# Loading the mixed values of the linear-attention scan from SyncE's queue instead of ScalarE's

## The chip, the cores and the metric

The kernel runs on one core of one Trainium2 chip. The metric is the device time of one execution, in microseconds (us); a comparison takes the median of several.

## The reference, cut to what matters

One layer of a diffusion backbone over 4096 grid tokens and 256 prompt tokens, width 1024. The input is RMS-normalised, modulated and multiplied by one input weight; four mixers read slices of the result (neighbourhood attention with 512 context keys, a gated short convolution, a Fourier mixing, and a gated linear attention that scans the tokens in both directions), and one output weight merges them. The changed code belongs to the linear attention, whose core per direction is:

```python
def gla_dir(q, k, v, log_a, s0):
    ...
    cum = jnp.cumsum(gc, axis=3)
    total = cum[:, :, :, -1:]
    q_dec = qc * jnp.exp(cum)
    k_inv = kc * jnp.exp(-cum)
    k_end = kc * jnp.exp(total - cum)
    att = jnp.where(causal, jnp.einsum('bhntk,bhnsk->bhnts', q_dec, k_inv), 0.0)
    o_intra = jnp.einsum('bhnts,bhnsv->bhntv', att, vc)
    upd = jnp.einsum('bhnsk,bhnsv->bhnkv', k_end, vc)
    decay = jnp.exp(total[:, :, :, 0])
    ...                       # state: s = decay * s + upd, chunk by chunk of 64 tokens
    o_inter = jnp.einsum('bhntk,bhnkv->bhntv', q_dec, s_start)
    return (o_intra + o_inter).reshape(b, h, s, DV), s_fin
```

Four heads of width 64; the attention beside it (4 heads of width 64) takes, for each grid row of 64 tokens, the keys of a window of 8 rows and 512 context keys.

## The kernel before, in words

The kernel has six stages, one after the other: modulation, two passes of the input projection, `attention_scan_stage`, the Fourier stage and the output stage. The stages leave their results in device memory. The change lies in `attention_scan_stage` alone.

That stage walks over 68 rows of 64 tokens (64 of the grid, 4 of the prompt). One turn of the loop does one row of attention and one step of the scan: a tile of 128 tokens of one direction `d`, with `d` = 0 at even rows and 1 at odd ones, so that both directions are through their 34 tiles when the rows are. Rows 4 to 57 are one hardware loop of 27 turns with two rows each, and rows 0 to 3 and 58 to 67 are written out. Each engine has its own program, and semaphores order them.

TensorE, in row r: `turn` for p = 0 (the exponentials of head pair 0 transposed, lines 1162 and 1167), `d_scores` (the scan's products, lines 1196 and 1204), `scores` of row r + 1 for p = 0 (lines 1142 to 1144), `values` for p = 0 (line 1183), then `turn`, `scores`, `d_out` (the scan's output, line 1213) and `values` for p = 1. `d_scores` waits until all 11 loads of its tile have landed: they count on one semaphore, `t_in[d]`. `values` needs `p_t`, half of which VectorE copies from PSUM (line 1329) and half ScalarE (line 1105).

VectorE, in row r: sums and `p_t`, masking of the scan's scores, state updates, the maxima of row r + 1, the copy of the scan's output, the normalised attention output `o_sb` (line 1343), and at the end `low_q` for row r + 2 (line 1247).

ScalarE, in row r: `p_t` and the exponentials of row r + 1 for both p, `high_q` for row r + 2 (line 1074), `store_out` (line 1099, it waits for the copy of the scan's output), then a wait for `o_mm` and `load_mixed_values` of the next tile of this direction (line 1082).

SyncE, in row r: half of the queries of row r + 2 (line 914), the wait for `o_mm` of row r - 1 and `load_tile` for the tile that row r + 1 uses (lines 923 to 928, seven DMAs), the other half of the queries, a wait until `o_sb` of row r is complete, the window of values of row r + 2 (line 938) and the store of `o_sb` (line 981).

`mix_r[d]` is the right operand of `d_out`. Half of its partitions for each head is the state, written by GpSimd; the other half is the values of the tile, 64 partitions by two heads by 64 numbers, brought by four DMAs of 32 KB. Those four are `load_mixed_values`.

Of the kernel before, what the change touches and what calls it, by code (L numbers as in the profile page):

```python
# [24 lines left out]
P = 128  # L25
# [9 lines left out]
HD = 64  # L35
# [13 lines left out]
P1_QK, P1_V, P1_G, P1_VD, P1_GD, P1_W = 0, 512, 768, 1024, 1280, 1536  # L49
# [23 lines left out]
def ahead(eng, *values):  # L73

    for v in values:
        if not isinstance(v, int):
            eng.compute_val(v)
# [740 lines left out]
def attention_scan_stage(nc, io, keep):  # L818
# [16 lines left out]
    DIRS = range(2)  # L835
    STEPS = N_TOK // P
# [4 lines left out]
    with stage(nc) as (ctx, new_sem):  # L841
# [39 lines left out]
        mix_r = both("mix_r", [P, 2, NH, HD])  # L881
# [7 lines left out]
        S = [{n: sem(f"{n}{d}") for n in names} for d in DIRS]  # L889
        t_in = [sem(f"t_in{d}") for d in DIRS]  # L890
# [3 lines left out]
        def before(d, i):  # L894

            return (0, i) if d else (1, i - 1)

        def piece(c):

            return c * PIECE, PIECE if c < N_GRID // PIECE else N_PROMPT  # L900

        def tile_of(d, i):
            if isinstance(i, int) and i >= GRID_T:
                return i if d == 0 else GRID_T + STEPS - 1 - i
            return i if d == 0 else GRID_T - 1 - i

        @block.sync
        def _(sp):
            for d in DIRS:
                sp.dma_start(s_at[d][:, :, :], io["state_gla"][0, 0, d].rearrange("(p h) k v -> (h k) p v", p=2)).then_inc(st_in, 16)  # L910

            def load_q(r, p):
                for h in range(2):
                    sp.dma_start(q2[h * HD:(h + 1) * HD, p, h * HD:(h + 1) * HD],
                                 io["qkt"][p, h * HD:(h + 1) * HD, bass.ds(r * GRID_W, GRID_W)]).then_inc(q_in[p], 16)

            def load_tile(d, i):
                tile = tile_of(d, i)
                tok = tile * P
                turned = lambda name: io[name][d, :, :, bass.ds(tok, P)].rearrange("p k t -> k p t")  # L920
                for h in range(2):
                    half = slice(h * HD, h * HD + HD)
                    sp.dma_start(mix_l[d][half, h::2, :], turned("qd")[half]).then_inc(t_in[d], 16)
                sp.dma_start(kd_t[d][:, :, :], turned("ki")).then_inc(t_in[d], 16)
                sp.dma_start(v_tok[d][:, :], io["p1"][bass.ds(tok, P), P1_VD:P1_GD]).then_inc(t_in[d], 16)
                sp.dma_start(dec[d][:, :], io["dec"][bass.ds(tile, 1), :, 4 * d:4 * d + 4].rearrange("a k n -> (a k) n")).then_inc(t_in[d], 16)
                for c in range(2):
                    sp.dma_start(ke[d][c * C:(c + 1) * C, c, :], io["ke"][bass.ds(tok + c * C, C), d * W_GRP:(d + 1) * W_GRP]).then_inc(t_in[d], 16)

            def load_keys(c):  # L930
                a, n = piece(c)
                for p in range(2):
                    if c:
                        sp.wait_ge(k_lo_done, 2 * c + p - 1)
                    sp.dma_start(k_raw[p][:, 0:n], io["qkt"][2 + p, :, a:a + n]).then_inc(k_in[p], 16)

            def load_values(r, rs, s):
                sp.dma_start(v_win[s][:, :, :], io["p1"][bass.ds(rs * GRID_W, W), P1_V:P1_G].rearrange("(m p) c -> p m c", p=P)).then_inc(v_in[s], 16)

            sp.wait_ge(q_zero, 1)  # L940
            for p in range(2):
                load_q(0, p)
            load_keys(0)
            flat = io["toep"].rearrange("n q x -> n (q x)")[:, GRID_W - 1:GRID_W - 1 + GRID_W * (P - 1)]
            skew = flat.rearrange("n (q x) -> q n x", x=P - 1)[:, :, 0:GRID_W]
            for h in range(NH):
                sp.dma_start(bias[(h % 2) * 64:(h % 2) * 64 + 64, h // 2], skew[:, h * NDR:(h + 1) * NDR, :]).then_inc(bias_in, 16)
            for s in range(2):
                load_values(s, 0, s)
            sp.wait_ge(consts, 2)  # L950
            for d in DIRS:
                load_tile(d, 0)

            for p in range(2):
                sp.wait_ge(q_lo_done, p + 1)
                load_q(1, p)
            sp.sem_inc(o_sent, 16)
            for r, rs, nxt, _, d, i in attention_rows(sp):
                pd, pi = before(d, i)
                ahead(sp, 2 * r + 3, 2 * r + 4, (r + 2) * GRID_W * 4, r * GRID_W * 4, (r - 2) * (GRID_W * P1_W * 4), pi + 1, tile_of(pd, pi + 1) * (P * P1_W * 4), tile_of(pd, pi + 1) * (P * 4),  # L960
                      tile_of(pd, pi + 1) * (P * 8 * 4), tile_of(pd, pi + 1) * (P * 2 * W_GRP * 4))
                more = not isinstance(r, int) or r + 2 < N_TOK // GRID_W
                if more:
                    sp.wait_ge(q_lo_done, 2 * r + 3)
                    load_q(r + 2, 0)
                if isinstance(r, int) and r < 4:
                    load_keys(r + 1)
                if not isinstance(r, int) or 1 <= r <= 2 * STEPS - 2:
                    sp.wait_ge(S[pd]["o_mm"], pi + 1)
                    load_tile(pd, pi + 1)  # L970
                if more:
                    sp.wait_ge(q_lo_done, 2 * r + 4)
                    load_q(r + 2, 1)
                sp.wait_ge(o_done, 4 * r + 8)
                if not isinstance(r, int):
                    load_values(r + 2, r + 2 - WIN_H // 2, d)
                elif r + 2 < ROWS:
                    load_values(r + 2, min(max(r + 2 - WIN_H // 2, 0), ROWS - WIN_H), d)
                if isinstance(r, int) and r == 3:
                    sp.dma_start(vp[:, :, :], io["p1"][N_GRID:N_TOK, P1_V:P1_G].rearrange("(m p) c -> p m c", p=P)).then_inc(vp_in, 16)  # L980
                sp.dma_start(io["ya"][bass.ds(r, 1)].rearrange("a t p d -> (a t) p d"), o_sb[:, :, :]).then_inc(o_sent, 16)

            for name, c0 in (("new_cache_k", W_GRP), ("new_cache_v", P1_V)):
                sp.dma_start(io[name].rearrange("a l h s d -> (a l h) s d"),
                             io["p1"][N_GRID:N_TOK, c0:c0 + W_GRP].rearrange("s (h d) -> h s d", h=NH)).then_inc(cache_out, 16)

            sp.wait_ge(o_sent, 16 * (N_TOK // GRID_W + 1))
            sp.wait_ge(cache_out, 32)
# [54 lines left out]
        def _(act):  # L1043
# [26 lines left out]
            def high_q(r, p):  # L1070
                act.wait_ge(q_in[p], 32 * r + 32)
                if not isinstance(r, int) or r:
                    act.wait_ge(s_done, 2 * r + p - 1)
                act.activation(q_hi[:, p, :], q2[:, p, :], ACT.Copy).then_inc(q_hi_done, 1)

            def load_mixed_values(d, i):
                tok = tile_of(d, i) * P
                for h in range(2):
                    other = slice((1 - h) * HD, (1 - h) * HD + HD)
                    values = io["p1"][bass.ds(tok, P), P1_VD:P1_GD].rearrange("(c s) (p h v) -> h s c p v", c=2, h=2, v=HD)[h]  # L1080
                    for c in range(2):
                        act.dma_start(mix_r[d][other, c, h::2, :], values[:, c]).then_inc(t_in[d], 16)

            for d in DIRS:
                load_mixed_values(d, 0)
            act.wait_ge(ckt_mm, 1)
            for p in range(2):
                act.activation(ck_hi[:, p, :], ps_t[p][:, :], ACT.Copy).then_inc(ckt_hi, 1)
# [12 lines left out]
            for r, rs, nxt, nrs, d, i in attention_rows(act):  # L1101
                for p in range(2):
                    if rs is not None:
                        act.wait_ge(t_done, 4 * r + 2 * p + 2)
                        act.activation(p_t[p][:, W:], ps_t[1][:, :], ACT.Copy).then_inc(t1_sb, 1)  # L1105
                    if nxt is not None:
                        exps(r + 1, nrs, p)
                if not isinstance(r, int) or r + 2 < N_TOK // GRID_W:
                    for p in range(2):
                        high_q(r + 2, p)  # L1110
                if isinstance(r, int) and r < 4:
                    high_keys(r + 1)
                store_out(d, i)
                if not isinstance(r, int) or r <= 2 * STEPS - 3:
                    act.wait_ge(S[d]["o_mm"], i + 1)
                    load_mixed_values(d, i + 1)
            for d in DIRS:
                act.wait_ge(S[d]["o_sent"], 16 * (STEPS + 1))
                act.wait_ge(S[d]["new_done"], 2 * STEPS + 2)
# [677 lines left out]
```

## Time and profile before

| | us |
|---|---|
| median of 3 runs | 3015.76 |
| lowest and highest | 3011.58, 3018.81 |
| the profiled execution's own time | 3015.76 |
| its span in the profile | 3014.1 |
| busy in the span: TensorE matmuls | 2664.2 (88%) |
| VectorE | 1427.7 (47%) |
| ScalarE | 962.8 (32%) |
| GpSimd | 660.3 (22%) |

The profiled execution's own time is the median itself, and it is 1.7 us above the span, so a difference read in the span can be set against the median directly. Times in the profile count from the start of the span. The stage of the change lies between about 1637 and 2425 us. PE is TensorE, PEld its weight loads, DVE VectorE, ACT ScalarE, POOL GpSimd; a "q" behind the name is that engine's sequencer, where DMAs are issued. An engine's idle time behind a name is put down to what came last before it went on; "issue" stands for a time in which it waited for no other engine.

### The profile page before, as it was taken

How to read it: one execution, taken by the hardware profiler on the slowest of the kernel's cores; microseconds unless marked ns; L12 is line 12 of the kernel's file. 1: busy time of each engine (PE TensorE's matmuls, PEld its weight loads, DVE VectorE, ACT ScalarE, POOL GpSimd, SP SyncE). 2: the span in 40 equal slices, each digit the busy share in tenths (PEclk: the TensorE clock that was granted, in tenths of full speed). 3: DMA queues.
4: the chain of work that ended last, by engine and by line, in shares of the span. 5: the costliest groups of instructions: out<-in, count | busy, mean ns of one | idle time of the engine just before them, and what ended most of it. 6: DMA issues, size and time to landing. Idle time of an engine off the chain costs nothing. (4 is left out here: it accounts for less than half of the span.)

```text
span 3014.1 us, 57335 instructions
## 1 busy us (share of the span) xinstructions
PE 2664.2 (88%) x19044; PEld 2148.5 (71%) x19044; DVE 1427.7 (47%) x3369; ACT 962.8 (32%) x1968; POOL 660.3 (22%) x1034
## 2 busy tenths in 40 slices
PE   3899999999999699999996788888888855599999
PEld 0788888888888488888885666766776622488887
DVE  2433333333333433333332777777777721555664
ACT  1444444444444422222221443434343311111110
POOL 2223333323333100000001111111111100344442
PEclk7899999999999799999998899999999978799999
DMA  7423333323332522222223444444444478766664
GB/s 278 154 96 108 112 115 112 110 97 106 112 115 77 185 91 90 99 104 90 91 99 103 134 132 130 124 132 133 124 128 133 122 243 223 222 205 208 209 205 141
DMA packets 394400, 413.95 MB, mean 137 GB/s; under 512 B 114270, under 2 KB 334718, under 8 KB 390756
## 3 DMA queue, kind: packets, MB, share of 16 engines
q1 hardware_dynamic: 332004, 359.72, 38.5%
q10 hardware_dynamic: 61152, 49.93, 5.1%
q0 software_dynamic: 1184, 3.53, 0.4%
q8 instruction: 35, 0.57, 0.1%
q14 instruction: 25, 0.20, 0.0%
HBM read 282.07 MB, written 131.48 MB: 137 GB/s over the span
## 5 line engine op out<-in xcount | busy, mean ns | idle before, releaser
L236 PE MATMUL p_ps_m<-p_w_hi,p_h_hi 128*128 128x512 f32 x1904 | 771.7, 405 | 19.5 <-DVE p_h_lo L727 19.5
L237 PE MATMUL p_ps_m<-p_w_lo,p_h_hi 128*128 128x512 f32 x1904 | 751.5, 395 | 0.0
L238 PE MATMUL p_ps_m<-p_w_hi,p_h_lo 128*128 128x512 f32 x1904 | 749.6, 394 | 0.0
L236 PEld LDWEIGHTS p_ps_m<-p_w_hi,p_h_hi 128*128 128x128 f32 x1904 | 359.7, 189 | 98.7 <-issue 20.2
L238 PEld LDWEIGHTS p_ps_m<-p_w_hi,p_h_lo 128*128 128x128 f32 x1904 | 359.3, 189 | 80.7
L237 PEld LDWEIGHTS p_ps_m<-p_w_lo,p_h_hi 128*128 128x128 f32 x1904 | 359.9, 189 | 72.8
L236 PE MATMUL o_ps_y<-o_w_hi,o_y_hi 128*128 128x512 f32 x544 | 217.7, 400 | 11.6 <-DVE o_y_lo L1702 9.7
L238 PE MATMUL o_ps_y<-o_w_hi,o_y_lo 128*128 128x512 f32 x544 | 217.9, 401 | 0.0
L237 PE MATMUL o_ps_y<-o_w_lo,o_y_hi 128*128 128x512 f32 x544 | 216.1, 397 | 0.0
L1036 POOL TENSOR_TENSOR a_mix_r<-a_s_mid,a_one 64x128 f32<-64x128 f32 x136 | 61.3, 451 | 624.8 <-DVE a_s_mid L1303 619.7
L1183 PE MATMUL a_ps_ou<-a_cv,a_p_t 128*64 128x64 f32 x2048 | 85.9, 226 | 107.2 <-ACT a_p_t L1105 99.6
L718 DVE TENSOR_TENSOR p_xt<-p_xt,p_ps_r 128x1024 f32<-128x1024 f32 x68 | 82.7, 1216 | 187.2 <-PE p_ps_r L629 187.2
L1183 PEld LDWEIGHTS a_ps_ou<-a_cv,a_p_t 128*64 128x64 f32 x2048 | 73.2, 139 | 132.6 <-issue 123.7
L1060 ACT ACTIVATE a_s_sb<-a_s_sb,a_neg_m 128x512 f32<-128x512 f32 x128 | 92.5, 723 | 234.1 <-DVE a_neg_m L1279 234.1
L721 DVE TENSOR_SCALAR p_xt<-p_xt,mod 128x128 f32<-128x128 f32 x544 | 145.9, 342 | 2.5
L1105 ACT ACTIVATE a_p_t<-a_ps_t 128x512 f32<-128x512 f32 x128 | 76.0, 594 | 201.1 <-issue 168.6
L502 POOL TENSOR_TENSOR p_la<-p_la,p_cum 128x512 f32<-128x512 f32 x34 | 43.8, 1287 | 426.8 <-ACT p_cum L539 426.8
L462 POOL TENSOR_TENSOR p_ve<-p_ss,p_eps 128x1 f32<-128x1 f32 x68 | 12.7, 186 | 565.1 <-ACT p_xr L526 565.1
L727 DVE TENSOR_TENSOR p_h_lo<-p_xt,p_h_hi 128x1024 fp32r<-128x1024 f32 x68 | 83.3, 1225 | 98.7 <-ACT p_h_hi L531 98.7
L236 PEld LDWEIGHTS o_ps_y<-o_w_hi,o_y_hi 128*128 128x128 f32 x544 | 103.3, 190 | 35.5 <-issue 12.2
L237 PEld LDWEIGHTS o_ps_y<-o_w_lo,o_y_hi 128*128 128x128 f32 x544 | 102.9, 189 | 24.9
L238 PEld LDWEIGHTS o_ps_y<-o_w_hi,o_y_lo 128*128 128x128 f32 x544 | 103.0, 189 | 24.1
(211 smaller groups left out, 4643.2 us busy)
## 6 DMA issues: line engine op xcount, KB each, us to landing
p_xr<-in_x_sample SPq DMA_DIRECT2D x64, 512.0 KB, 4.5
p_xt<-in_x_sample_t SPq DMA_DIRECT2D x64, 512.0 KB, 5.3
a_v_win<-s_p SPq DMA_DIRECT2D x64, 512.0 KB, 4.2
s_p<-p_rows SPq DMA_DIRECT2D x34, 768.0 KB, 3.6
o_x<-in_x_sample SPq DMA_DIRECT2D x32, 512.0 KB, 4.5
out_y_sample<-o_y ACTq DMA_DIRECT2D x32, 512.0 KB, 3.0
o_u<-s_conv_u SPq DMA_DIRECT2D x102, 128.0 KB, 3.1
m_wm<-in_w_mod SPq DMA_DIRECT2D x8, 1536.0 KB, 15.8
```

What stands on the lines that cost most here:

```text
L236: pe.matmul(out, left_hi(k), right_hi(k), start=(k == 0), stop=False)
L237: pe.matmul(out, left_hi(k), right_lo(k), start=False, stop=False)
L238: last = pe.matmul(out, left_lo(k), right_hi(k), start=False, stop=(k == K8 - 1))
L462: pool.tensor_tensor(ve[s][:, :], ss[s][:, :], eps[:, 0:1], ALU.add).then_inc(ve_done, 1)
L502: pool.tensor_tensor(la[:, :, :], la[:, :, :], cum[:, :, :], ALU.subtract).then_inc(la_done, 1)
L718: dve.tensor_tensor(xt[s][:, :, :], xt[s][:, :, :], ps_r[:, s, :].unsqueeze(1).broadcast_to([P, K8, P]), ALU.mult).then_inc(normed, 1)
L721: last = dve.tensor_scalar(xt[s][:, k, :], xt[s][:, k, :], keep["mod"][:, 1, k, j:j + 1], keep["mod"][:, 0, k, j:j + 1], ALU.mult, ALU.add)
L727: dve.tensor_tensor(h_lo[s][:, :, :], xt[s][:, :, :], h_hi[s][:, :, :], ALU.subtract).then_inc(lo_done, 1)
L1036: pool.tensor_tensor(mix_r[d][half, c, h::2, :], src[half, :, :], one[half, :, :], ALU.mult).then_inc(S[d]["kept"], 1)
L1060: act.activation(s_sb[p][:, 0:W], s_sb[p][:, 0:W], ACT.Exp, bias=neg_m[:, p:p + 1], accum_out=sums[:, p, 0:1])
L1105: act.activation(p_t[p][:, W:], ps_t[1][:, :], ACT.Copy).then_inc(t1_sb, 1)
L1183: last = pe.matmul(ps_o[p][rows, h * HD:(h + 1) * HD], p_t[p][:, m * P + h * GRID_W:m * P + (h + 1) * GRID_W], v[:, (2 * p + h) * HD:(2 * ...
```

## The change

The four DMAs of `load_mixed_values` leave ScalarE's program and are issued from SyncE's, at the end of `load_tile`. They count on the same semaphore as before. ScalarE's wait for `o_mm` goes with them; SyncE's wait for `o_mm` ahead of `load_tile` was there already. For the first tiles the eight DMAs (four for each direction) go from the start of ScalarE's program to SyncE's first two `load_tile`.

```diff
             def load_tile(d, i):
...
                 for c in range(2):
                     sp.dma_start(ke[d][c * C:(c + 1) * C, c, :], io["ke"][bass.ds(tok + c * C, C), d * W_GRP:(d + 1) * W_GRP]).then_inc(t_in[d], 16)
+                for h in range(2):
+                    other = slice((1 - h) * HD, (1 - h) * HD + HD)
+                    values = io["p1"][bass.ds(tok, P), P1_VD:P1_GD].rearrange("(c s) (p h v) -> h s c p v", c=2, h=2, v=HD)[h]
+                    for c in range(2):
+                        sp.dma_start(mix_r[d][other, c, h::2, :], values[:, c]).then_inc(t_in[d], 16)
...
-            def load_mixed_values(d, i):
-                tok = tile_of(d, i) * P
-                for h in range(2):
-                    other = slice((1 - h) * HD, (1 - h) * HD + HD)
-                    values = io["p1"][bass.ds(tok, P), P1_VD:P1_GD].rearrange("(c s) (p h v) -> h s c p v", c=2, h=2, v=HD)[h]
-                    for c in range(2):
-                        act.dma_start(mix_r[d][other, c, h::2, :], values[:, c]).then_inc(t_in[d], 16)
-
-            for d in DIRS:
-                load_mixed_values(d, 0)
             act.wait_ge(ckt_mm, 1)
...
                 store_out(d, i)
-                if not isinstance(r, int) or r <= 2 * STEPS - 3:
-                    act.wait_ge(S[d]["o_mm"], i + 1)
-                    load_mixed_values(d, i + 1)
```

## Rows read from the trace of the kernel before

**Rows 1.** Busy time and granted clock of the rows in the loop.

```profile
core 0: us, PE busy (x) PEld busy (x) DVE busy (x) ACT busy (x) POOL busy (x), PEclk, DMA share, GB/s
1720.00:2318.00 598.00, 505.85 (x7464) 416.94 (x7465) 445.84 (x1437) 238.83 (x638) 95.84 (x212) 0.95 0.47 129
```

**Rows 2.** Waits of the engines, 1720 to 2318 us: us in total, times, longest.

```profile
ACT a_p_t L1105 <- issue: 149.6, 52, 3.9
...
PE a_ps_ou L1183 <- ACT a_p_t L1105: 87.8, 52, 2.7
```

**Rows 3.** Waits of SyncE's sequencer in the same stretch.

```profile
SPq L938 <- DVE a_o_sb L1343: 112.3, 53, 4.4
```

**Rows 4.** Timeline, one row and a line of the next: start, duration, instruction, [idle before].

```profile
1800.40 0.60 PE L1167 MATMUL a_ps_t<-ident,a_s_sb 128*128 128x128 f32 x4
...
1800.93 0.69 PE L1196 MATMUL a_ps_x<-a_v_tok,a_ke 128*64 128x64 f32 x16
...
1801.32 0.64 ACTq L1082 DMA_DIRECT2D a_mix_r<-s_p  x1
...
1802.13 2.23 ACTq L1082 DMA_DIRECT2D a_mix_r<-s_p  x3
...
1804.47 0.60 ACT L1105 ACTIVATE a_p_t<-a_ps_t 128x512 f32<-128x512 f32 x1 [2.46 <-issue]
...
1805.21 0.69 PE L1183 MATMUL a_ps_ou<-a_cv,a_p_t 128*64 128x64 f32 x16 [1.28 <-ACT a_p_t L1105]
...
1816.33 0.69 PE L1183 MATMUL a_ps_ou<-a_cv,a_p_t 128*64 128x64 f32 x16 [2.06 <-ACT a_p_t L1105]
```

**Rows 5.** Timeline of SyncE's issues in the same row.

```profile
1802.62 1.17 SPq L914 DMA_DIRECT2D a_q<-s_qkt  x2
1803.98 1.44 SPq L923 DMA_DIRECT2D a_mix_l<-s_qd  x2
1805.52 0.54 SPq L924 DMA_DIRECT2D a_kd_t<-s_ki  x1
1806.27 0.33 SPq L925 DMA_DIRECT2D a_v_tok<-s_p  x1
...
1807.30 1.22 SPq L928 DMA_DIRECT2D a_ke<-s_ke  x2
1808.70 1.12 SPq L914 DMA_DIRECT2D a_q<-s_qkt  x2
1811.47 0.39 SPq L938 DMA_DIRECT2D a_v_win<-s_p  x1
...
1813.18 1.30 SPq L914 DMA_DIRECT2D a_q<-s_qkt  x2
```

**Rows 6.** SyncE's first issue in three rows: row 4, the one after 1813.18, row 58.

```profile
1720.71 1.34 SPq L914 DMA_DIRECT2D a_q<-s_qkt  x2
...
1825.57 1.17 SPq L914 DMA_DIRECT2D a_q<-s_qkt  x2
...
2327.28 1.20 SPq L914 DMA_DIRECT2D a_q<-s_qkt  x2
```

**Rows 7.** Busy time and clock of two microseconds; columns as in the first group.

```profile
1818.00:1820.00 2.00, 2.00 (x10) 1.90 (x9) 1.39 (x5) 0.68 (x3) 0.00 (x0) 0.50 0.39 110
```

**Rows 8.** The tile mix_r, 1700 to 2000 us: ns least/median/most of an issue, then landing.

```profile
L1082 ACTq DMA_DIRECT2D a_mix_r<-s_p x104: 606/620/758, 1705.5 to 1994.1; - x104
...
DMA to landing us min/median/max: 2.3/3.3/4.2
```

**Rows 9.** Timeline of ScalarE at the start of the stage.

```profile
1648.85 5.52 ACTq L1082 DMA_DIRECT2D a_mix_r<-s_p  x8
1654.41 1.08 ACT L1088 ACTIVATE a_ck_hi<-a_ps_t 128x512 fp32r<-128x512 f32 x2 [21.79 <-issue]
```

**Rows 10.** SyncE's issues between rows 64 and 65, written out.

```profile
2397.87 1.82 SPq L914 DMA_DIRECT2D a_q<-s_qkt  x2
2399.73 0.58 SPq L981 DMA_DIRECT2D s_ya<-a_o_sb  x1
```

## The prediction

> **What bounds the kernel now.** The page's busy shares say little here, since the change touches one stage; I first cut that stage's loop out with the table of stretches. TensorE is busy 506 of 598 us there, VectorE 446, ScalarE 239 [rows 1]. No engine is full: the stage runs on a ring of waits, and what a moved DMA is worth is read from the two sequencers that issue DMAs.
>
> The second view is the list of waits of the engines. ScalarE's `p_t` was held 149.6 us by "issue", and TensorE's `values` waited 87.8 us in 52 rows for that `p_t`, 1.7 us a row [rows 2]. The timeline of one row shows why. The transposes that `p_t` reads end at 1801.00. ScalarE's sequencer issues the four DMAs of line 1082 from 1801.32 to 1804.36, and `p_t` starts at 1804.47. TensorE starts `values` at 1805.21, after 1.28 us of idle time behind `p_t` [rows 4]. So the four issues do stand on the path today, on ScalarE.
>
> The third view is the same list for SyncE's own sequencer, the fourth its timeline. In a row SyncE issues 13 DMAs. From the first query load at 1802.62 to the end of the second at 1809.82 it issues without a stop, then it waits until 1811.47 for `o_sb`, then come window, store and the next row at 1813.18 [rows 5]. This wait is its only one in the loop: 112.3 us in 53 rows, 2.12 us a row [rows 3]. Rows 4 to 57 take 2327.28 - 1720.71 = 606.57 us, or 11.23 us each [rows 6]. SyncE is thus occupied for 11.23 - 2.12 = 9.11 us of a row. The one row gives the same: 7.20 for the unbroken part, one gap of 0.19 and 1.71 from the window's issue to the next start, together 9.10 [rows 5]. I take 9.10. This is the reader's main point: SyncE looks idle in a table of busy time, because issues aren't counted there, and has only about 2.2 us left in a row of 11.23.
>
> **The change, part by part.**
>
> *What ScalarE loses.* Four issues a row. The wait for `o_mm` removed with them costs nothing today: `store_out` just ahead already waited for a copy that itself comes after `o_mm`. Without the issues `p_t` can start up to 2.46 us earlier and `values` as soon as the scores are done: TensorE's path gets up to 1.28 us shorter in this row, 2.06 in the next [rows 4], 1.7 in the mean. That gain counts only if nothing else keeps the row long.
>
> *What SyncE gets.* The same four issues. On ScalarE one takes 0.620 us (median) and lands 3.3 us after its start [rows 8]. SyncE's nearest by form is line 923, also 64 partitions by two pieces: two in 1.44 us with one gap between, so about 0.62 each, and the gap is the 0.19 us between 1803.79 and 1803.98 [rows 5]. I price one at 0.62 + 0.19 = 0.81 us, four at 3.24. The bounds are the other rows of SyncE: line 928 (64 partitions, one piece) at 1.22 for two, 0.70 with the gap, and line 925 (128 partitions) at 0.33 + 0.19 = 0.52. The form decides for 0.81. Nothing hides this beyond SyncE's wait.
>
> *The sum of a loop row.* 9.10 + 3.24 = 12.34 us of SyncE's own work. It waits for nothing in that sum, so no other engine can shorten it. Against 11.23 that is +1.11 us a row, and 54 rows give +60 us. ScalarE's gain is then worth nothing, as TensorE, shortened or not, waits for SyncE.
>
> The Trainium skill (DMA: Bandwidth & Descriptors, Issuing engines are not separate DMA queues) says that issuing on several engines only saves the sequencer's time to initiate, "which is usually small relative to the DMA itself". It speaks against my sum, since a small time would vanish in SyncE's wait. The trace does not bear "small" out here: 3.0 us for four issues beside a landing of 3.3 us [rows 4, 8]. The same page of the Trainium skill (Anatomy of one DMA) puts a sequencer's dispatch at about 50 ns; an estimate from it has SyncE's row grow by 0.2 us and the change gain.
>
> *What is late next.* The tile of row r + 1 is complete only when the last mixed values land. Counted from SyncE's start S of row r: the last `ke` issue ends at S + 5.90, the fourth new one starts at S + 8.5, and lands 3.3 later, at S + 11.8 (with the bounds 2.3 and 4.2 of the landings [rows 8], S + 10.8 to S + 12.7). Before, `d_scores` at 1800.93 led SyncE's start at 1802.62 by 1.7 us [rows 4, 5]; now it follows the landing, only 0.5 us ahead of the next start. TensorE's own row is at most 10.56 - 1.28 = 9.28 us, so it idles 12.34 - 9.28 = 3.1 us a row there. From `d_scores` (1800.93) to the window's issue (1811.47) is 10.54 us, or 9.26 without the 1.28 us on ScalarE, and 1.71 more lead to the next start of SyncE [rows 4, 5]. That chain over two rows is 11.8 + 9.26 + 1.71 = 22.8, 11.4 a row: below 12.34, so it does not decide. Behind the new issues stand the second query load, the window and the store. The last query issue starts at about S + 9.9 and, landing in 2.3 to 3.3 us like `mix_r`, is there by S + 12.2 to S + 13.2. ScalarE's `high_q` and VectorE's `low_q` follow it, both in front of the next row's work on their engines. This chain starts within a microsecond or so of the one above, has the same way to `o_sb` from there, and is hidden with it. The window is used two rows later.
>
> *Start of the stage.* ScalarE spends 5.52 us on eight issues, and its first work starts 0.04 us behind them [rows 9]. Without them it starts earlier by up to 5.5 us; SyncE's first query load for row 1 comes 8 × 0.66 = 5.3 us later. I take -4 us (bounds 0 and -5.5).
>
> *Rows written out.* There the gap between issues is 0.04 us [rows 10], so four cost 2.64. In rows 0 to 3 and 58 to 63 this meets a wait of about 2.1: +0.5 each, +5 us for the ten. From row 64 on SyncE has no wait left (1.82 + 2397.87 = 2399.69, the next issue at 2399.73 [rows 10]): three loads of a tile remain at +2.64, and the last landing is later by 3.3 - 2.3 = 1.0, if `ke` lands like the fastest of `mix_r` [rows 8], an estimate: +9 us.
>
> Total: 60 - 4 + 5 + 9 = +70 us. The profiled execution's time, 3015.76, is the median of the runs, so the forecast is about 3086 us.
>
> **The rivals.**
>
> *The clock joins in.* Some rows run at the lower level: at 1818 to 1820 us the granted clock is 0.50, 1.2 GHz [rows 7], after TensorE had stood idle for 2.06 us until 1816.33 [rows 4], and this row of SyncE took 1825.57 - 1813.18 = 12.39 us against 10.56 for the one before [rows 5, 6], 1.8 more. With 3.1 us of idle time a row it may come in nearly every row. Then the two-row chain is 22.8 + 1.8 = 24.6, 12.3 a row, level with SyncE's sum. If landings go to 4.2 as well, and ScalarE's 1.28 us isn't regained, it is 24.6 + 0.9 + 1.28 = 26.8, or 13.4. Near the far end, at 13.1, the loop costs +101 us and all +111: 3127 us. For it: the new idle time stands in one piece. Against: a lower clock fills that idle time first. Chance 0.20.
>
> *A cheaper issue.* At the 0.70 of line 928 a row is 11.90: +36, with some +5 for start and end 3057 us. Chance 0.12. At the 0.52 of line 925 it is 11.18: -3, which the rows at the end give back: no change. Chance 0.04.
>
> *Faster.* SyncE's four issues cost little, and ScalarE's relief decides. The point is 0.53 us an issue in the loop, (11.23 - 9.10) / 4; below it rows get shorter. At 0.33, the duration of line 925 with no gap, a row is 10.42 us: -44 us, start and end cancel, and it is 2972 us. TensorE's path, 1.7 us a row shorter in the mean, allows it. Against it is every issue of SyncE over 64 partitions [rows 5]. Chance 0.08. The rule of the Trainium skill quoted above (DMA: Bandwidth & Descriptors) would come out here.
>
> *How the numbers follow.* My own case has 0.56. The predicted time is its time, 3086. The range leaves out the faster and the unchanged case and the far side of the clock's: 3050 to 3127 us. Within 0.2% (6 us) is about what a measurement of this kernel can't tell from no change. Faster 0.08, same 0.04, slower 0.88.
>
> **What the changed profile would show.** SyncE's list of waits has lost the wait for `o_sb` or nearly so; its loop rows are 12.3 us apart, all alike, where they were 10.56 and 12.39; the four issues of `mix_r` take 0.62 us each there. ScalarE's `p_t` is no longer behind "issue". TensorE waits for a DMA ahead of line 1196, about 3 us a row. The prediction is wrong if the issue on SyncE costs under 0.53 us, if SyncE still waits for `o_sb`, or if rows go far past 12.3 us with the clock near 0.7 in the loop.

## The result, and the profile after

The change makes the kernel slower: 3088.38 us (median of 4 runs, 3085.36 to 3091.01) against 3013.67 us of the kernel before (median of 4 runs with those beside it), a ratio of 1.0245, 95% interval 1.0226 to 1.0264. The forecast was 3086 us. The two profiled executions have spans of 3014.1 and 3089.4 us, so the profile has 75.3 us to explain, where the medians differ by 74.7.

The stretch of the loop, to be set beside [rows 1], with the same columns. After the change rows 4 to 57 last from 1722.58 to 2393.60 us.

```profile
1720.00:2390.00 670.00, 543.46 (x7567) 439.22 (x7568) 454.44 (x1460) 245.43 (x647) 97.85 (x216) 0.91 0.42 117
```

VectorE and ScalarE do what they did (454 and 245 us busy, against 446 and 239), in 670 us instead of 598. The waits of SyncE's sequencer, which answer to [rows 3] (here 1720 to 2400 us):

```profile
SPq L914 <- DVE a_q_lo L1239: 11.5, 27, 0.6
SPq L943 <- DVE a_o_sb L1335: 2.2, 1, 2.2
```

The wait for `o_sb`, 112.3 us before, is gone but for one row; line 943 is the old line 938. The new entry, 0.43 us in every second row, turned out below to be no wait. SyncE's timeline of one row, which answers to [rows 5]:

```profile
1812.09 1.19 SPq L914 DMA_DIRECT2D a_q<-s_qkt  x2
1813.47 1.43 SPq L923 DMA_DIRECT2D a_mix_l<-s_qd  x2
...
1816.89 1.25 SPq L928 DMA_DIRECT2D a_ke<-s_ke  x2
1818.24 3.00 SPq L933 DMA_DIRECT2D a_mix_r<-s_p  x4
1821.42 1.17 SPq L914 DMA_DIRECT2D a_q<-s_qkt  x2
1822.90 0.39 SPq L943 DMA_DIRECT2D a_v_win<-s_p  x1
1823.46 0.37 SPq L986 DMA_DIRECT2D s_ya<-a_o_sb  x1
1824.72 1.21 SPq L914 DMA_DIRECT2D a_q<-s_qkt  x2
```

There is no opening left: from 1812.09 to 1822.59 each issue follows within some 0.2 us of the last, the window's load comes 0.31 us later, and the next row after 1.82 us more. The row takes 12.63 us; its neighbour, from 1799.95 in the same timeline, 12.14; and so on in turn through the loop, where before it was 10.5 to 13.0. The mean over the 54 rows is (2393.60 - 1722.58) / 54 = 12.43 us against 11.23.

An issue of `mix_r` in SyncE's program costs what it cost in ScalarE's, but it lands sooner (1700 to 2000 us, beside [rows 8]):

```profile
L933 SPq DMA_DIRECT2D a_mix_r<-s_p x96: 598/614/631, 1700.8 to 1994.0; - x96
...
DMA to landing us min/median/max: 2.0/2.2/3.0
```

The waits of the engines, beside [rows 2], 1720 to 2390 us:

```profile
ACT a_q_hi L1079 <- DMA a_q<-s_qkt: 119.5, 53, 3.8
...
PE a_ps_x L1188 <- DMA a_mix_r<-s_p: 106.0, 52, 3.7
ACT a_p_t L1100 <- issue: 27.1, 53, 0.7
```

ScalarE's `p_t` has 27.1 us behind "issue" where it had 149.6, and TensorE's wait for it (87.8 us) is off the list. In its place TensorE waits 2.0 us a row for the tile at `d_scores`, and ScalarE 2.3 us a row for the second query load. Who waits for whom has changed; that neither wait sets the row's length is what the experiments have to show.

The rows before are of two kinds, and the mean of 11.23 us hides it. These are two neighbours of the kernel before, by SyncE's first issues [rows 5, 6], with the columns of [rows 1]:

```profile
1802.62:1813.18 10.56, 9.25 (x142) 7.59 (x141) 8.36 (x27) 4.44 (x12) 1.80 (x4) 1.00 0.50 127
1813.18:1825.57 12.39, 10.28 (x140) 8.57 (x139) 8.40 (x28) 4.56 (x12) 1.80 (x4) 0.86 0.42 123
```

So read, 34 of the 48 rows between 1740 and 2290 us have a granted clock of 1.00 and take 10.51 to 11.08 us, 10.68 in the mean; the other 14 have 0.86 or 0.87, ran in part at 1.2 GHz, and take 12.38 to 13.00, 12.53 in the mean. The change has no such split: its 43 rows there are all 12.12 to 12.15 or 12.62 to 12.64 us, at clocks from 0.82 to 1.00.

Where the 75.3 us are, by SyncE's store of `o_sb` in rows 0, 3, 57 and 66, and the first issue of the stage behind:

| stretch | before | after | difference | forecast |
|---|---|---|---|---|
| up to row 0's store | 1680.81 | 1676.52 | -4.3 | -4 |
| rows 1 to 3 | 38.82 | 44.97 | +6.2 | +2 |
| rows 4 to 57 | 607.07 | 671.53 | +64.5 | +60 |
| rows 58 to 66 | 87.39 | 94.89 | +7.5 | +12 with the next |
| from there to the next stage | 17.85 | 21.16 | +3.3 | |
| the stages behind | 582.2 | 580.3 | -1.8 | 0 |

### The profile page after: what moved, and what is told of

Its sections match the earlier page's. It is cut to its first block and busy times, and to the rows that moved or that the text cites. A ratio compares the mean times of both kernels' runs of the same rounds, so it can differ in the third digit from the quotient of the medians.

```text
span 3089.4 us, 57252 instructions
## 1 busy us (share of the span) xinstructions
PE 2706.7 (88%) x19044; PEld 2171.3 (70%) x19044; DVE 1429.6 (46%) x3369; ACT 966.3 (31%) x1968; POOL 659.8 (21%) x1034
## 5 line engine op out<-in xcount | busy, mean ns | idle before, releaser
L236 PE MATMUL o_ps_y<-o_w_hi,o_y_hi 128*128 128x512 f32 x544 | 217.5, 400 | 11.6 <-DVE o_y_lo L1694 9.7
L1188 PE MATMUL a_ps_x<-a_v_tok,a_ke 128*64 128x64 f32 x1088 | 52.5, 245 | 125.0 <-DMA a_mix_r<-s_p 124.9
L1188 PEld LDWEIGHTS a_ps_x<-a_v_tok,a_ke 128*64 128x64 f32 x1088 | 43.9, 153 | 140.0 <-issue 118.1
L1239 DVE TENSOR_TENSOR a_q_lo<-a_q,a_q_hi 128x128 fp32r<-128x128 f32 x136 | 39.5, 292 | 205.0 <-ACT a_q_hi L1079 204.8
```

The source lines that it names most:

```text
L236: pe.matmul(out, left_hi(k), right_hi(k), start=(k == 0), stop=False)
L1188: last = pe.matmul(ps_u[64 * (h % 2):64 * (h % 2) + 64, c, h // 2, :], ke[d][:, c, h * HD:(h + 1) * HD], v_tok[d][:, h * HD:(h + 1) * HD], ...
L1239: dve.tensor_tensor(q_lo[:, p, :], q2[:, p, :], q_hi[:, p, :], ALU.subtract).then_inc(q_lo_done, 1)
```

## The experiments

Each ran beside the kernel before on the same chip. "Row" is the mean over rows 4 to 57, read like the table above, from store to store.

| run | median us | ratio to before, 95% | row us |
|---|---|---|---|
| before | 3013.67 to 3017.91 | 1 | 11.24 |
| the change | 3088.38 | 1.0245 [1.0226, 1.0264] | 12.44 |
| four spare loads on SyncE | 3165.81 | 1.0482 [1.0465, 1.0500] | 13.66 |
| no issues in the rows | 2932.58 | 0.9713 [0.9697, 0.9730] | 9.85 |
| two and two | 3001.16 | 0.9942 [0.9925, 0.9958] | 10.88 |
| own wait | 3088.99 | 1.0233 [1.0216, 1.0250] | 12.43 |
| spare loads behind the queries | 3108.12 | 1.0295 [1.0270, 1.0321] | 12.70 |
| on GpSimd | 2931.08 | 0.9715 [0.9693, 0.9738] | 9.85 |
| merged queries | 3045.91 | 1.0095 [1.0071, 1.0118] | 11.71 |
| two and two, merged queries | 2958.99 | 0.9808 [0.9784, 0.9831] | 10.30 |
| merged queries, own wait | 3011.76 | 0.9979 [0.9968, 0.9990] | 11.25 |
| queries first | 3092.72 | 1.0253 [1.0233, 1.0274] | 12.52 |

### Is it SyncE's issue time, or the late landing?

**Own wait.** The change, with the mixed values on another semaphore that only `d_out` waits for.

```diff
-    LOADS = 11
+    LOADS = 7
...
-                        sp.dma_start(mix_r[d][other, c, h::2, :], values[:, c]).then_inc(t_in[d], 16)
+                        sp.dma_start(mix_r[d][other, c, h::2, :], values[:, c]).then_inc(r_in[d], 16)
...
             def d_out(d, i):
+                pe.wait_ge(r_in[d], 64 * (i + 1))
```

> The change, with the mixed values on a semaphore of their own that TensorE waits for only at d_out, some 7 us later than d_scores; d_scores waits for the seven other loads. Issue theory: SyncE's row stays 12.2 to 12.4 us, about 3085 us. Landing theory: d_scores comes some 3 us earlier and the loss is gone, about 3015 us or less.

3088.99 us, 12.43 us a row: nothing changed. TensorE's wait moved from `d_scores` to `values`. So the wait for the mixed values at `d_scores` is not what makes the row long in the change.

**Four spare loads on SyncE.** The kernel before, ScalarE's issues untouched:

```diff
             def load_tile(d, i):
...
+                if not (isinstance(i, int) and i == 0):
+                    sp.wait_ge(spare_in[d], 64 * i)
+                for h in range(2):
...
+                    for c in range(2):
+                        sp.dma_start(spare[d][other, c, h::2, :], values[:, c]).then_inc(spare_in[d], 16)
```

> The kernel before, with four more loads a row on SyncE: copies of the mixed values into a spare tile that nobody reads and nobody waits for, behind load_tile. ScalarE keeps its own four. Issue theory (SyncE's sequencer is full): a row is 9.10 + 3.2 = 12.3 us, about 3088 us, as with the change itself. Landing theory (the tile is complete too late): no engine waits for these loads and ke is issued as early as before, so about 3014 us.

3165.81 us, 13.66 us a row. Loads that no engine's work needs lengthen the kernel by 4.8%, so the late landing of the mixed values can't be the cause here. But the issue theory missed as well, by 78 us. SyncE's rows alternate between 12.71 us and some 14.6, and in the long ones it does wait. Its own waits, then TensorE's for `p_t`, 1740 to 2280 us:

```profile
SPq L947 <- DVE a_o_sb L1354: 44.0, 19, 2.4
```

```profile
PE a_ps_ou L1194 <- ACT a_p_t L1116: 135.0, 40, 5.9
```

TensorE waits 3.4 us a row for `p_t`, twice as long as before. A long row, from the timeline:

```profile
1807.84 0.31 ACT L1085 ACTIVATE a_q_hi<-a_q 128x128 fp32r<-128x128 f32 x1 [2.64 <-DMA a_q<-s_qkt]
...
1808.71 2.99 ACTq L1093 DMA_DIRECT2D a_mix_r<-s_p  x4
...
1812.18 0.60 ACT L1116 ACTIVATE a_p_t<-a_ps_t 128x512 f32<-128x512 f32 x1 [4.03 <-issue]
...
1812.92 1.12 PE L1194 MATMUL a_ps_ou<-a_cv,a_p_t 128*64 128x64 f32 x16 [5.59 <-ACT a_p_t L1116]
```

ScalarE's program has this order: `high_q` (late, since the second query load is 3.2 us later), `store_out`, the four issues, `p_t`. Before, most of the issues' 3 us lay beside TensorE's products, which then idled 1.28 us [rows 4]; behind a late `high_q` all of it lies in TensorE's idle time of 5.59 us. And the clock joins in: the products at 1812.92 take 1.12 us where those of [rows 4] take 0.69. All 20 long rows (14.36 to 14.64 us) have a granted clock of 0.76 or 0.77, all 20 short ones 1.00. How much of the 1.8 us between them is the wait and how much the clock, no run separates.

**Spare loads behind the queries.** The same four loads, issued after the second query load.

```diff
                     load_q(r + 2, 1)
+                if not isinstance(r, int) or 1 <= r <= 2 * STEPS - 2:
+                    load_spare(pd, pi + 1)
                 sp.wait_ge(o_done, 4 * r + 8)
```

> As the run with four spare loads a row on SyncE (3166 us, 13.6 us a row), but issued behind the second query load instead of ahead of it. If SyncE's sum alone counted, the place would not matter, and the excess of that run over 12.3 us a row would stay: 3166 us. If the excess is the second query load, which is 3.2 us late there and has ScalarE's high_q, its four issues and p_t behind it, it goes away: SyncE's sum of 12.3 us a row is left, about 3090 us.

3108.12 us: 58 of the 78 us go, and SyncE has no wait left in the stretch. So the late query load, with ScalarE's issues and the low clock behind it, was most of the excess. Of the other 20 us, 6 are at the stage's start, where ScalarE keeps its eight issues (row 0's store is at 1682.77, in the change at 1676.52), and 14 in rows 4 to 57. There some issues of SyncE take longer, so the window's load (1740 to 2280 us; least, median, most ns):

```profile
L950 SPq DMA_DIRECT2D a_v_win<-s_p x42: 387/457/596, 1750.3 to 2270.1; - x42
```

In the change it is 387 throughout, and the store of `o_sb` goes from 0.37 to 0.50 us in the mean: together 0.2 of the 0.3 us a row. ScalarE's four issues fall beside them, but this alone is not the reason: in the kernel before, 24 window loads lie beside such issues too, and none took longer than 0.39 us. The cause stays open.

### What the issues cost on ScalarE

**No issues in the rows.** The kernel before without the four loads; only the first tile of each direction is loaded.

```diff
-                if not isinstance(r, int) or r <= 2 * STEPS - 3:
-                    act.wait_ge(S[d]["o_mm"], i + 1)
-                    load_mixed_values(d, i + 1)
```

> The kernel before without the four loads of mixed values in the rows (only the first tile of each direction is loaded, so the scan's output is computed from old values; everything else is done). It prices the issues on ScalarE. If they stood on the path there, rows lose 1.3 to 2 us of TensorE's wait for p_t, SyncE's 9.10 us being below that: about 9.5 us a row, 2925 to 2945 us. If they were hidden: 3014 us.

2932.58 us, 9.85 us a row: four issues on ScalarE cost 1.4 us a row, though they take 3. About 0.9 of it is seen at the same clock (9.78 us between 1740 and 2290 us, against the 10.68 of the full-clock rows before); the rest is that the long rows at the low clock are gone. SyncE still waits for `o_sb`, 40.1 us in 55 rows, so it isn't the bound here.

**Two and two.** `h = 0` on SyncE, `h = 1` on ScalarE.

```diff
+                values = io["p1"][bass.ds(tok, P), P1_VD:P1_GD].rearrange("(c s) (p h v) -> h s c p v", c=2, h=2, v=HD)[0]
+                for c in range(2):
+                    sp.dma_start(mix_r[d][HD:2 * HD, c, 0::2, :], values[:, c]).then_inc(t_in[d], 16)
...
-                for h in range(2):
+                for h in (1,):
```

> Half of the change: two of the four issues on SyncE, two left on ScalarE. Issue theory: SyncE needs 9.10 + 1.6 = 10.7 us a row, less than the 11.23 of before, and ScalarE's relief of about 1.6 us counts until SyncE's sum is reached: 10.7 us a row, about 2985 us, faster than before. A theory of a cost in proportion (each load on SyncE is late by itself) gives half the loss, about 3050 us.

3001.16 us, 10.88 us a row: faster than before, by 0.6%, and 16 us short of the forecast. In proportion it would have been 3050. Half of the change gains and the whole loses, since two issues (1.6 us) fit into SyncE's wait of 2.1 us and four do not. Its loop rows are 10.56 and 11.05 us in turn, 10.81; the sum had 10.7. That is 0.1 us more than the full-clock rows before, so at the same clock nothing is gained; the gain is that 49 of 50 rows now run at a granted clock of 1.00 and the rows of 12.5 us are gone. TensorE's longest wait for `p_t` is 1.7 us here, where it was 2.7.

### Taking other issues from SyncE

**Merged queries.** The change, with two query DMAs a row instead of four.

```diff
+            def load_both(r):
+                for h in range(2):
+                    sp.dma_start(q2[h * HD:(h + 1) * HD, :, h * HD:(h + 1) * HD],
+                                 io["qkt"][0:2, h * HD:(h + 1) * HD, bass.ds(r * GRID_W, GRID_W)].rearrange("p k t -> k p t")).then_inc(q_in[0], 16)
...
-                    sp.wait_ge(q_lo_done, 2 * r + 3)
-                    load_q(r + 2, 0)
+                    sp.wait_ge(q_lo_done, 2 * r + 4)
+                    load_both(r + 2)
...
-                    sp.wait_ge(q_lo_done, 2 * r + 4)
-                    load_q(r + 2, 1)
```

> The change, with the queries of both head pairs loaded by two DMAs a row instead of four, ahead of load_tile. Issue theory: SyncE's 12.2 us lose the second pair, 1.17 + 0.19, and the merged pair costs about 0.3 us more: some 11.1 us a row, 3010 to 3025 us. If the place of the mixed values on SyncE's queue is what hurts, and not its load, the time stays near 3088 us.

3045.91 us: 42 us less than the change, 21 us above the top of the estimate. SyncE's rows without a wait are 10.98 and 11.39 us, 11.2 in the mean where the sum had 11.1, but others are 11.6 to 12.8, with a wait:

```profile
SPq L948 <- DVE a_o_sb L1335: 20.8, 19, 1.8
```

**Merged queries, own wait.** The two edits together.

> The change with merged queries (3046 us, 11.7 us a row, of which SyncE waits 0.4 to 0.5 for o_sb) and the mixed values on their own semaphore, awaited at d_out. With SyncE's own work down to 11.2 us a row the late landing should be what fills the rest: if so, d_scores comes earlier, SyncE's wait for o_sb goes and a row is 11.2 us, 3020 us. If something else fills it: 3046 us.

```diff
-    LOADS = 11
+    LOADS = 7
...
+                pe.wait_ge(r_in[d], 64 * (i + 1))
...
+                    load_both(r + 2)
```

3011.76 us (10 runs), 11.25 us a row. The wait for `o_sb` is gone, and all rows in the loop's middle are 10.98 or 11.39 us. So the late landing is a second bound, which lies between 11.2 and 12.4 us a row: hidden in the change, seen as soon as SyncE's own work is shorter. The clock has a part in it: the granted clock of 1740 to 2280 us is 0.93 without and 0.97 with the own wait, and without it the rows above 11.5 us are all among those that ran in part at the lower level.

**Two and two, merged queries.**

> Two issues of mixed values on SyncE, two on ScalarE, and the queries merged as in the run before. Issue theory: SyncE needs about 9.5 us a row and ScalarE has 1.5 us of issues ahead of p_t, of which TensorE sees at most 0.5: 9.9 to 10.4 us a row, 2940 to 2970 us.

```diff
+                    load_both(r + 2)
...
+                    sp.dma_start(mix_r[d][HD:2 * HD, c, 0::2, :], values[:, c]).then_inc(t_in[d], 16)
...
+                    act.dma_start(mix_r[d][0:HD, c, 1::2, :], values[:, c]).then_inc(t_in[d], 16)
```

2958.99 us, 10.30 us a row, as estimated and 1.9% faster than before. From 1740 to 2280 us SyncE waits for `o_sb` again, 35.4 us in 53 rows, and the granted clock is 1.00.

**Queries first.** The change, with the second query load ahead of `load_tile`.

```diff
+                if more:
+                    sp.wait_ge(q_lo_done, 2 * r + 4)
+                    load_q(r + 2, 1)
                 if not isinstance(r, int) or 1 <= r <= 2 * STEPS - 2:
                     sp.wait_ge(S[pd]["o_mm"], pi + 1)
                     load_tile(pd, pi + 1)
-                if more:
-                    sp.wait_ge(q_lo_done, 2 * r + 4)
-                    load_q(r + 2, 1)
```

> The change with both halves of the queries issued ahead of load_tile, the same number of issues. In the change SyncE waits 0.43 us in every second row for low_q, which follows the second query load. Issue theory: that wait goes, SyncE's own 12.2 us a row are left, about 3077 us. The tile then lands 1.3 us later; if landings set the row together with the low clock, it is slower than the change, 3100 us or more.

3092.72 us, neither of the two numbers. ScalarE no longer waits for a query load, yet SyncE's rows are still 12.12 and 12.6 to 12.8 us in turn, with a few of 13.0 to 13.9; SyncE waits for `o_sb` in six of them, 6.4 us in all. SyncE's timeline from the window's load to the next row:

```profile
1817.09 0.39 SPq L943 DMA_DIRECT2D a_v_win<-s_p  x1
1817.66 0.45 SPq L986 DMA_DIRECT2D s_ya<-a_o_sb  x1
1818.99 2.55 SPq L914 DMA_DIRECT2D a_q<-s_qkt  x4
```

From window to next start is 1.90 us in the second of the loop's two rows, as long as the 1.82 of the change, and no wait for `low_q` is listed any more. So the 0.43 us that the profile put down to `low_q` were the sequencer's own work at the branch back (1.42 us in the other rows). The gap behind the store says the same: 0.48 and 0.88 us in turn in the change, 0.46 and 0.88 with the spare loads behind the queries, where no wait is listed, and 0.47 and 0.78 in the kernel before. The change's row is SyncE's own work altogether.

### A version that beats both

**On GpSimd.** The four issues in GpSimd's program, between the two copies of the state, on their own semaphore.

```diff
             for r, _, _, _, d, i in attention_rows(pool):
+                pd, pi = before(d, i)
+                ahead(pool, pi + 1, tile_of(pd, pi + 1) * (P * P1_W * 4))
+                fetch = not isinstance(r, int) or 1 <= r <= 2 * STEPS - 2
+                if fetch:
+                    pool.wait_ge(S[pd]["o_mm"], pi + 1)
                 keep_state(d, i, 0)
+                if fetch:
+                    load_mixed_values(pd, pi + 1)
                 keep_state(d, i, 1)
```

> The four loads of mixed values issued by GpSimd between its two copies of a row, on a semaphore of their own that d_out waits for. Issue theory: neither SyncE (9.10 us a row) nor ScalarE carries them, so the row is near that without any issues, 9.8 us: 2930 to 2950 us. GpSimd idles about 9 us a row, so it can take some 2 us an issue. If its issues cost more than that, or land late, rows grow again: above 3000 us.

2931.08 us, 2.85% faster than before and as fast as the kernel without those issues. Issues and landing of `mix_r`, and the stretch of the loop:

```profile
L1045 POOL DMA_DIRECT2D a_mix_r<-s_p x220: 585/592/633, 1747.1 to 2276.9; - x110
...
DMA to landing us min/median/max: 2.0/3.1/4.9
```

```profile
1720.00:2240.00 520.00, 489.26 (x7425) 393.22 (x7426) 438.88 (x1432) 236.77 (x636) 218.76 (x424) 1.00 0.55 146
```

An issue costs GpSimd 0.59 us, hardly less than the others; but GpSimd idled some 9 us a row before, and nothing on the path stands behind it. TensorE is busy 94% of the stretch, and the granted clock is 1.00, which is 2.4 GHz; part of the gain on the kernel before is the clock, as in the run without the issues.

## Why the prediction was right or wrong, point by point

**The number.** The forecast was +70 us, and the profile has +75.3. That 3086 comes within 2.4 us of 3088.38 is in part luck: with a fourth run the median of the kernel before is 2.1 us below the one that the forecast started from, and the misses of the parts (+4 in rows 1 to 3, +4.5 in the loop, -1 in the last rows, -2 behind the stage) offset each other in part.

**SyncE's row, 9.10 + 3.24 = 12.34 us: held.** The regular rows are 12.14 and 12.63, 12.38 in the mean, all of it SyncE's own work, as queries-first, own-wait and the spare loads show from three sides. The issue cost 0.614 us plus a gap (four in 3.00 and 0.18, together 3.18), against 0.62 + 0.19. The loop gave +64.5 for +60, where two longer rows stand at its start.

**The wait that is left and what it takes in: held.** SyncE's wait for `o_sb` is gone, and two issues fit into it where four did not.

**"ScalarE's gain is then worth nothing": wrong as put.** It does not shorten the row below SyncE's sum, but without it the row would not come down to that sum: with the issues on both engines (spare loads) it is 13.66, not 12.3. The prediction priced ScalarE's issues in the two-row chain at 1.28 us; behind a late `high_q` their whole 3 us lie in TensorE's idle time, with the low clock behind it. The relief is what keeps that chain hidden.

**What is late next: right in place, too large in size.** `mix_r` lands 2.2 us after its issue on SyncE, not 3.3, so TensorE waits 2.0 us a row there and not 3.1. That the chain through it does not decide was right in the change (own wait: no difference) and stops being so when SyncE's own work is 11.2 us a row (merged queries).

**Start of the stage: held**, -4.3 for -4.

**Rows 0 to 3: mis-sized**, +6.2 for +2, of which row 2 alone has 4.1. The keys are split there too: the second query load of row 1 holds ScalarE's `high_q` 2.28 us, the split of the keys follows, and SyncE's key load, which waits for it, comes at 1695.17, 2.72 us after its query issues end. From 1640 to 1740 us SyncE waits 6.8 us for the split keys, where it was 2.7. The prediction looked only at SyncE's wait for `o_sb`.

**The last rows: held**, +7.5 and +3.3 for +12.

**The clock: as the rival had it, without its price.** The granted clock in the loop went from 0.95 to 0.91. In the row shown, TensorE had idled 2.25 us until 1823.13, and `d_scores` then took 1.12 us instead of the 0.69 of [rows 4]. The lower level now touches all but one of 43 rows, as the rival said, but they are equally long whether it takes much of them or little, since SyncE's own work is the longer part; its +101 us did not come. What the prediction did not draw from [rows 6, 7] is that the long rows of the kernel before are those at the lower clock: the step from 11.24 to 12.44 is +1.7 us on the full-clock rows and none on the others.

**The Trainium skill's rule** (DMA: Bandwidth & Descriptors, Issuing engines are not separate DMA queues) is that issuing from several engines saves only the sequencer's time to initiate, usually small beside the DMA. The first half agrees: with the issues on GpSimd the kernel is as fast as without them (2931 and 2933 us). The time is not small here, 0.61 us an issue beside a landing of 2.2; the place of four issues is worth between -2.85% and +2.45% of the kernel. The 50 ns that the prediction took from the same page of the Trainium skill (Anatomy of one DMA) stand there for DMAs that GpSimd issues, and SyncE's issues measured 0.33 us at the least.

## What to carry to other kernels

Add up what a sequencer does in one turn of the loop, issues, gaps and loop work, and subtract its waits: this is the length below which the turn can't go, and a table of busy time doesn't show it. An issue moved to another engine is free only up to that engine's wait, so move as many as fit, or give them to an engine with nothing on the path behind it. A load that is moved ahead of others makes each of them late, and what stands behind those in an engine's program can then lie on the path, where it lay beside other work before. And look at the granted clock row by row before comparing means: here 14 of 48 rows before were long ones that ran in part at the lower level, and half of the change gained by losing them.

## What the runs showed of the hardware

The same four DMAs took 0.62 us an issue on ScalarE, 0.61 on SyncE and 0.59 on GpSimd, but landed after 3.3, 2.2 and 3.1 us. SyncE's issue of `v_tok`, 128 partitions in one piece, took 0.33 us, those of 64 partitions 0.47 to 0.62, though they moved half its bytes or less. SyncE's window load took 0.39 us, beside ScalarE's issues too, but 0.46 in the median and 0.60 at most in the run with spare loads behind the queries. The branch back of the loop cost SyncE 0.4 us of its own in the change (a gap of 0.88 us behind the store instead of 0.48), which the profile put down to a wait for VectorE. TensorE's granted clock was 1.00 in all the loop's middle rows of three runs (no issues, GpSimd, two and two with merged queries), whose longest listed waits of TensorE there are 0.7, 0.7 and 1.9 us; in the rows shown of the others the lower level was seen behind idle pieces of 2.06 us (before), 2.25 (the change) and 5.59 (spare loads).
